# Row counts that divide by 15, and another order of the expert weight loads, in a mixture-of-experts encoder block

**Profile.** One profiled execution on the slowest core, in us unless ns is written; L12 is line 12 of the kernel. 1 busy time (PEld: TensorE's weight loads), 2 busy tenths in 40 slices (PEclk: granted clock), 3 DMA queues, 4 the chain that ended last, 5 costly groups with the idle time before them and its releaser, 6 DMA issues. The chain is left out here.

```text
span 1434.7 us, 16947 instructions
## 1 busy us (share of the span) xinstructions
PE 1188.3 (83%) x5606; PEld 606.6 (42%) x5606; DVE 389.7 (27%) x729; ACT 239.5 (17%) x368; POOL 161.1 (11%) x290
## 2 busy tenths in 40 slices
PE   7999999999859887778877887887887878788780
PEld 6888888888723323223222332232232223222220
DVE  6755555564611111111111111111111111111114
ACT  5433323332201101100110011011011001100111
POOL 1000000000011111111111111111111111111101
PEclk9999999999869999999999999999999999999995
DMA  8633333334299999999999999999999999999934
GB/s 286 221 102 89 88 101 88 89 116 183 113 356 350 407 409 415 411 412 406 411 413 416 413 414 419 416 416 418 416 409 415 411 406 411 405 414 413 414 154 176
DMA packets 75858, 459.86 MB, mean 321 GB/s; under 512 B 13248, under 2 KB 13248, under 8 KB 26560
## 3 DMA queue, kind: packets, MB, share of 16 engines
q1 hardware_dynamic: 70560, 451.23, 79.4%
q0 software_dynamic: 5280, 8.40, 1.7%
HBM read 453.63 MB, written 10.81 MB: 324 GB/s over the span
## 5 line engine op out<-in xcount | busy, mean ns | idle before, releaser
L657 PE MATMUL bank<-ring,arena 128*64 128x512 f32 x2048 | 502.1, 639 | 177.1 <-DMA ring<-in_w_up 174.9
L657 PEld LDWEIGHTS bank<-ring,arena 128*64 128x64 f32 x2048 | 151.2, 145 | 525.8 <-issue 309.1
L681 PE MATMUL y_ps<-ring,arena 128*64 128x512 f32 x1024 | 233.8, 598 | 3.2 <-ACT arena L817 1.0
L1087 DVE COPY arena<-bank 128x512 f32<-128x512 f32 x64 | 44.3, 692 | 698.9 <-PE bank L645 698.9
L507 PE MATMUL bank<-ring_r 128*128 128x512 f32 x640 | 200.6, 395 | 9.2 <-DVE ring_r L869 9.2
L817 ACT ACTIVATE arena<-bank 128x256 f32<-128x256 f32 x64 | 24.6, 384 | 664.8 <-PE bank L669 664.8
L507 PEld LDWEIGHTS bank<-ring_r 128*128 128x128 f32 x640 | 120.2, 190 | 33.4 <-issue 9.1
L507 PE MATMUL bank<-ring_r,arena_r 128*128 128x512 f32 x320 | 125.6, 393 | 0.0
L681 PEld LDWEIGHTS y_ps<-ring,arena 128*64 128x64 f32 x1024 | 69.3, 136 | 119.6 <-issue 116.8
L429 POOL DMA_INDIRECT y_rows<-arena,sca_idx x64 | 56.9, 889 | 560.7 <-issue 531.7
L1097 DVE COPY arena<-y_ps 64x512 f32<-64x512 f32 x64 | 44.3, 693 | 152.3 <-PE y_ps L681 152.3
(11 more groups left out here) (147 smaller groups left out, 627.0 us busy)
## 6 DMA issues: line engine op xcount, KB each, us to landing
ring<-in_w_gate SPq DMA_DIRECT2D x128, 1024.0 KB, 20.1
ring<-in_w_up SPq DMA_DIRECT2D x128, 1024.0 KB, 28.4
ring<-in_w_down SPq DMA_DIRECT2D x128, 1024.0 KB, 28.0
arena<-in_w_in SPq DMA_DIRECT2D x56, 512.0 KB, 3.6
ring<-y_rows SPq DMA_DIRECT2D x4, 1024.0 KB, 8.2
arena<-in_w_out SPq DMA_DIRECT2D x7, 512.0 KB, 3.2
ring<-in_xT SPq DMA_DIRECT2D x4, 512.0 KB, 6.7
resid<-in_x SPq DMA_DIRECT2D x1, 2048.0 KB, 7.7
```

What stands on the lines that cost most here:

```text
L657: last = pe.matmul(bank[b][k * CAP:(k + 1) * CAP, :], xs[b][:, c, :], ring[:, 3 * s + k, c * FE:(c + 1) * FE], start=(c == 0), stop=(c == ...
L681: last = pe.matmul(bank[4 + b][h * CAP:(h + 1) * CAP, :], hidT[:, c, :], ring[:, 3 * s + DOWN, c * D + h * HALF:c * D + (h + 1) * HALF], s ...
L1087: dve.tensor_copy(xs[b].rearrange("p c r -> p (c r)"), bank[6]).then_inc(xs_ready, 1)
```

**Timings so far.**

- time, median of 3: 1435.57 us (1435.25 to 1436.08)
- profiled execution: 1436.44 us, its span 1434.7 us
- TensorE busy: 83% of the span
- VectorE, ScalarE, GpSimd busy: 27%, 17%, 11%
- expert stage, first to last matmul: 410.57 to 1398.2 us
- transfer share and rate, 1100 to 1200 us: 1.01 of 16 engines, 409 GB/s
- TensorE busy there: 81.11 of 100 us
- bytes moved in all: 459.86 MB

**Computes.**

```python
def reference(x, ...):                      # x: 1 x 512 x 1024, float32
    h = _rmsnorm(x, g_mix)
    u, v, cb, cc, xc, ga, gb = jnp.split(h @ w_in, PROJ_SPLITS, axis=-1)     # w_in: 1024 x 7168
    y_a = _spatial_gate(jax.nn.gelu(u), jax.nn.gelu(v), w_s, b_s, g_sgu)
    y_b = cb * _short_conv(cc * xc, w_conv)
    x = x + (jax.nn.sigmoid(ga) * y_a + jax.nn.sigmoid(gb) * y_b) @ w_out
    h2 = _rmsnorm(x, g_ffn).reshape(-1, D_MODEL)
    return _rmsnorm(x + _hier_moe(h2, ...), g_final)

def _hier_moe(h, w_rg, w_re, w_gate, w_up, w_down):
    # each token: the best of 8 groups, then the best 2 of its 8 experts (64 experts, 1024 assignments)
    ...
    def expert_block(args):                 # xe: the rows of one expert
        xe, e = args
        hid = jax.nn.silu(xe @ w_gate[e]) * (xe @ w_up[e])     # 1024 x 512 each
        return hid @ w_down[e]                                 # 512 x 1024
    ...
    return jnp.zeros_like(h).at[row_tok].add(y_rows)
```

**Modification.** The pass takes up to 60 rows of an expert instead of 64, and the gathers and scatters move 15, 30 or 60 rows instead of 16, 32 or 64; the tiles and matmuls keep their 64 rows. SyncE issues the weight loads in the order in which TensorE uses them: gate and up of expert n + 1, then down of expert n.

```diff
--- before.py
+++ after.py
@@ -51,8 +51,11 @@
 FE = 512
 NF = FE // P
 CAP = 64
-SIZES = (CAP // 4, CAP // 2, CAP)
-MAXPASS = T // CAP
+
+
+ROWS = 60
+SIZES = (ROWS // 4, ROWS // 2, ROWS)
+MAXPASS = -(-T // ROWS)
 SLOTS = 3
 UNIT = NC * FE
 GATE, UP, DOWN = range(3)
@@ -331,29 +334,36 @@
             load_down(2, 2, 1)
             sp.dma_start(g_fin, g_final.partition_broadcast(P)).then_inc(gf_in, 16)
 
-            def load_expert(e, freed, s):
+            def refill_gate_up(e, s, freed):
 
                 for h in range(2):
                     sp.wait_ge(gu_used[h], freed)
                     load_gate_up(e, s, h)
+
+            def refill_down(e, s, freed):
                 for h in range(2):
                     sp.wait_ge(dn_used[h], freed)
                     load_down(e, s, h)
 
-            with sp.Fori(1, NE // SLOTS) as i:
-                for s in range(SLOTS):
-                    load_expert(SLOTS * i + s, SLOTS * i + s - SLOTS + 1, s)
-            load_expert(NE - 1, NE - SLOTS, 0)
+            def refill_pass(n0):
+
+
+                refill_gate_up(SLOTS, 0, n0 + 1)
+                with sp.Fori(1, NE // SLOTS) as i:
+                    for s in range(SLOTS):
+                        refill_gate_up(SLOTS * i + s + 1, (s + 1) % SLOTS, n0 + SLOTS * i + s - SLOTS + 2)
+                        refill_down(SLOTS * i + s, s, n0 + SLOTS * i + s - SLOTS + 1)
+                refill_down(NE - 1, 0, n0 + NE - SLOTS)
+
+            refill_pass(0)
             n_pass = passes(sp)
             with sp.If(n_pass > 1):
                 with sp.Fori(1, n_pass) as p:
                     n0 = NE * p
                     for s in range(SLOTS):
-                        load_expert(s, n0, s)
-                    with sp.Fori(1, NE // SLOTS) as i:
-                        for s in range(SLOTS):
-                            load_expert(SLOTS * i + s, n0 + SLOTS * i + s - SLOTS + 1, s)
-                    load_expert(NE - 1, n0 + NE - SLOTS, 0)
+                        refill_gate_up(s, s, n0)
+                        refill_down(s, s, n0)
+                    refill_pass(n0)
 
             scatters = sp.to_reg(16 * (NE // 2) * n_pass)
             sp.wait_ge(np_ready, 1)
@@ -388,7 +398,7 @@
                       allow_small_or_imprecise_dtypes=True).then_inc(consts, 1)
             pool.iota(idv[:].rearrange("p t k -> p (t k)"), pattern=[[P, NT], [T, 2]], base=1, channel_multiplier=1,
                       allow_small_or_imprecise_dtypes=True).then_inc(consts, 1)
-            pool.iota(thr[:], pattern=[[CAP, MAXPASS]], base=0, channel_multiplier=0,
+            pool.iota(thr[:], pattern=[[ROWS, MAXPASS]], base=0, channel_multiplier=0,
                       allow_small_or_imprecise_dtypes=True).then_inc(consts, 1)
             pool.wait_ge(ms_ready, 1)
             pool.tensor_tensor(rst[:], msq[:], mhalf[:], ALU.pow).then_inc(rms_ready, 1)
@@ -1100,7 +1110,7 @@
             with dve.Fori(0, n_pass) as p:
                 n0, i0 = NE * p, (NE // 2) * p
                 dve.wait_ge(rv_ready, 2 * NT * p + 2 * NT)
-                dve.tensor_scalar(iota_r[:], iota_r[:], float(CAP), None, ALU.add).then_inc(tab_step, 1)
+                dve.tensor_scalar(iota_r[:], iota_r[:], float(ROWS), None, ALU.add).then_inc(tab_step, 1)
                 dve.wait_ge(tab_ps, p + 1)
                 dve.tensor_copy(tb_v[:], bank[7][0:CAP, 0:NE]).then_inc(tab_step, 1)
                 dve.wait_ge(totals, 4 * p + 1)
@@ -1109,7 +1119,7 @@
                 dve.scalar_tensor_tensor(size_f, total[:], float(SIZES[0]), over_1, ALU.is_gt, ALU.add
                                          ).then_inc(totals, 1)
                 dve.wait_ge(totals, 4 * p + 3)
-                dve.tensor_scalar(total[:], total[:], float(-CAP), None, ALU.add).then_inc(totals, 1)
+                dve.tensor_scalar(total[:], total[:], float(-ROWS), None, ALU.add).then_inc(totals, 1)
                 dve.wait_ge(tab_step, 5 * p + 2)
 
                 dve.tensor_scalar(tb_e[:], tb_v[:], 0.5, float(OUT_OF_RANGE), ALU.is_lt, ALU.mult).then_inc(tab_step, 1)
```

**Forecast.** The prediction took the expert stage as bound by the weight stream, transfer engines full at about 414 GB/s. Start 3.5, end 6 and engines 1 summed to 10.5 us gained, giving 1425.0 us, range 1418.0 to 1430.5.

**After the run.** Change in run time: -0.66%.

| | before | after |
|---|---|---|
| time, median | 1435.82 us (1435.25 to 1437.39) | 1425.78 us (1425.29 to 1427.21) |
| ratio | | 0.9934, 95% interval 0.9922 to 0.9947 |
| span of the profiled execution | 1434.7 us | 1425.5 us |
| expert stage, first transposes to last matmul | 410.57 to 1398.2 us | 411.97 to 1389.1 us |

The kernel is 10.0 us faster. The stage ahead of the experts ended 1.4 us later in the profiled execution, and the expert stage took 977.1 us instead of 987.6: 10.5 us less. The stretch behind the last matmul kept its length (1398.2 to 1434.7, 1389.1 to 1425.5).

The account below looks back on a forecast made before the run.

Parts of the forecast that it names:

- The steady part: Middle of the expert stage's weight stream: no bytes go away, so it should keep its period, 15.2 us of weights per expert.
- Start: Stream start, 430 to 435 us: issuing expert 4's gate and up before expert 3's down takes 3.5 us off the stream.
- End: Stream end: last gate and up land 5.1 us earlier, half a down follows the last weights: 1392 instead of 1398.2, 6 us.
- Engines: Gathers and scatters on 15 transfer engines: up to 5 us won if the slowest is spared, else 1.6 lost; 1 us counted.
- The other side: Slower case: one expert has 61 to 64 tokens, forcing a second pass over all experts, about 2400 us; called improbable.

**Why the prediction was right in its sum and uneven in its parts.**

The main cause: the expert stage is bound by its stream of weights, and the new order of the loads closes a hole at the start of the stream and moves the last gate and up loads ahead of a down load at its end. With the order alone the kernel took 1426.4 us, beside 1435.68 us before on the same chip; the whole change took 1425.78 us. With the old order back at the start alone it took 1431.37 us, 5.0 us more than with the order alone, and with the old order back at the end alone 1432.07 us, 5.7 us more. With the new order at the two ends alone, at the end for the last twelve experts, it took 1425.74 us. The forecast was 1425.0 us.

*The steady part is bound by the stream and keeps its period.* Right. The stream ran at 412 GB/s over 400 us before and after. (Of the 177.1 us of idle time that the forecast gave to gate and up, 174.9 us ended with one of their loads.) SyncE's waits for a down slot to come free fell from 127.0 to 69.1 us and those for a gate/up slot rose from 27.2 to 53.3 us, but the transfer share stood at 1.01 all the while. In the kernel with 45 experts in the old order the waits for down slots were 106.5 us, and it was no slower. The Trainium skill (HBM Reference, Specifications) has a core that streams alone at about 425 GB/s, bounded by its 16 DMA engines. The trace comes within 3% of it: 412 GB/s with the transfer share at 1.01.

*Start: the down load of expert 3 holds back a gate and up load whose slot is free, 3.5 us.* The mechanism was right, its size too small: putting the start back cost 5.0 us. The term was read from one window of 5 us with the transfer share at 0.30, times 0.7. But the stream was below its rate for longer than its engines were idle. With the start put back, the 5 us behind the hole have share 0.97 and move only 329 GB/s, where the changed kernel moves 429 GB/s in a window like it. Counted in bytes, 299 GB/s before against 413 GB/s after, over 20 us, is 2.3 MB or 5.5 us, close to what was measured.

*End: with the last down load but one put behind the last gate and up, only half a down is left behind the last weights to land, 6 us.* The size came near: 5.7 us was measured, of which up to 0.3 us belongs to that run's granted clock, 0.60 and 0.71 around a wait of 6.29 us; in the kernels before and after the change it was 1.00 at that place. But this step failed in its account. The last landing did not set the end. After the change the last load was issued at 1355.8 us and landed 30.0 us later, at 1385.8, and half a down behind them would have ended at 1387.6; the last matmul ended at 1389.1. The last down starts at 1385.43, 0.55 us after TensorE's work before it, when ScalarE's copy is there, and it waits for no load. From the last gate/up half to the last down it takes 9.6 us before and after. What set the end is when the last gate and up land, with TensorE's chain of gate/up, down and down behind them, 13.2 us. The rows before the change said so: that half started at 1384.97 us, 5.1 us earlier is 1379.9, and 13.2 us behind it is 1393.1, not 1392. The loads did come one down load earlier, 2.1 MB or 5.1 us; with the old order at the end the two halves came 5.1 and 5.3 us later. The last landing is close behind as a limit: the second half of the last down needs its weights at about 1387.2 us (an estimate, half of its 3.65 us behind its start), 1.4 us after they landed.

*Engines: rows that divide by 15 may spare the slowest transfer engine, 1 us on average.* Wrong, and worth nothing that could be measured: with the rows alone the kernel took 1436.15 us beside 1435.68 us before (ratio 1.0003, 0.9994 to 1.0012). The unevenness that the step rested on is real, but the rows don't cure it: the transfer share at 1380 to 1390 us was 0.25 and 0.06 before, and 0.30 and 0.06 with the new rows. The step took it that one engine is left out each time. The Trainium skill (DMA: Bandwidth & Descriptors, Why a DMA increments its semaphore by 16 and not by 1) says that a transfer issued from GpSimd which splits into k shares, k below 16, goes to k consecutive engines from a round-robin cursor. By that rule the engine left out would change from transfer to transfer, and none would be spared for good. The null result agrees with it, but no run here shows which engine carried which rows, so why the unevenness stays is not settled.

*The other side: a second pass over all experts, about 2400 us.* It did not come: as many gate/up matmuls ran after as before, 2048.

So 3.5 + 6 + 1 = 10.5 us forecast stood against 5.0 and 5.7 us for the two ends, each taken away alone, and nothing for the rows. The start was too small by about as much as the engines were too large, and that the sum came out was in part luck. The two ends add up to 10.7 us where the order alone gave 9.3 and the whole change 10.0; the runs of one kernel lie up to 3 or 4 us apart, so whether the two overlap is open.

**What to carry to other kernels.**

In a stage bound by one stream of loads, the order of the loads can change nothing to be seen in the steady part and still pay at both ends: at the start, a load that must wait for a late buffer should not stand ahead of one whose buffer is free, and at the end, the load with the longest work behind it should come first. The new order needs a few loads of lead at the end: with only the last gate and up moved ahead, the kernel won 8.0 us, with the last twelve 9.4. Size a hole in a stream by the bytes over a stretch that reaches well beyond it, not by the idle share of the one window. At the end of a stream, follow the consumer back from its last instruction and see which load it really waited for; the last to land need not be it.

**What the runs showed of the hardware.**

- The 16 transfer engines do not end together, though the weights went out in equal large loads. When no more loads were issued, the mean share fell over some 20 us (before: 0.57, 0.38, 0.25, 0.06 in four windows of 5 us from 1370 us on), and a load that TensorE waits for is there only when the slowest of them has done its part. The last 0.06 over 5 us is 4.8 us of one engine, at 25 GB/s: so about one engine alone carried the last stretch. Why is open.
- A stream that had run dry came back at a high share before it came back at full rate: share 0.97 with 329 GB/s in the first 5 us behind the hole at the start, against 412 GB/s in the steady part. In the kernel after the change, dry up to 420 us, windows of 1 us from 421 us on have 0.93 with 197 GB/s, 0.85 with 319 and 1.08 with 459. So the coming back itself took some 2 us there; why the rate stayed low for longer behind the hole is not settled.
- A wait of 6.29 us on TensorE was followed by matmuls at a granted clock of 0.71 over 5 us, where two waits of 1.20 and 1.28 us at the same place left it at 1.00. The length of the wait just ahead does not tell it all: behind a wait of 1.99 us in the kernel after, the clock over 1355 to 1360 us was 0.73, and 32 matmuls took 8.78 us in all, the wait for their second half included.

```profile
1355.00:1360.00 5.00, 3.89 (x12) 1.47 (x14) 0.02 (x1) 0.00 (x0) 0.91 (x1) 0.73 1.02 426
1356.11 8.78 PE L667 MATMUL bank<-ring,arena 128*64 128x512 f32 x32 [1.99 <-DMA ring<-in_w_up]
```
